# The key unit first, x and its weights in three pieces, dummy multiplications ahead of them

## What was changed

The key unit becomes unit 0, and the queries units 1 to 4. x (all 274 columns) and the key unit's weights are loaded in pieces of a quarter, a quarter and a half of the contraction. The key unit writes banks 4 and 5, which no other unit of this stage uses, and the sums for its heads go to banks 6 and 7. TensorE multiplies a matrix of ones by itself 18 times before the first piece and 4 times before each of the other two. The key unit's results are read after unit 1, when the norm's factors are there.

```diff
-QUERIES = (0, 1, 3, 4)
-U_K, U_V = 2, 5
+QUERIES = (1, 2, 3, 4)
+U_K, U_V = 0, 5
...
+PIECES = (slice(0, KT // 4), slice(KT // 4, KT // 2), slice(KT // 2, KT))
...
-            for h in range(HALVES):
-                ks = slice(HK * h, HK * (h + 1))
-                sp.dma_start(x[:, ks, :], io["x"][:, ks, :]).then_inc(x_in[h], 16)
-                if h == 0:
+            for i, ks in enumerate(PIECES):
+                sp.dma_start(x[:, ks, :], io["x"][:, ks, :]).then_inc(x_in[i], 16)
+                if i == 0:
                     sp.dma_start(small[:, :], io["small"]).then_inc(small_in, 16)
-                for r in range(2 * h, 2 * h + 2):
-                    cols = slice(r * UW // QUARTERS, (r + 1) * UW // QUARTERS)
-                    sp.dma_start(raw[:, 0, cols], io["first"][r]).then_inc(first_in[r], 16)
+                cols = slice(ks.start * UW // KT, ks.stop * UW // KT)
+                sp.dma_start(raw[:, 0, cols], io[f"first{i}"]).then_inc(first_in[i], 16)
...
-                if n == 1:
-                    sp.dma_start(x_halo[:, :, :], io["x_halo"]).then_inc(halo_in, 16)
...
-            def first_unit():
...
+            def keep_awake(times):
+
+                for _ in range(times):
+                    pe.matmul(banks[:, 7, 0:P], ones[:, :], ones[:, :], start=True, stop=True)
...
             def key_unit():
 
-                load_wait(U_K)
-                pe.wait_ge(bank_read, BANK_READS[U_K - 2])
-                pe.wait_ge(halo_ready, 1)
-                for k in range(KT):
-                    for t in range(2):
-                        mm = pe.matmul(pair(U_K)[:, t, 0:XC], block_of(U_K, 2 * k + t), xw[:, k, :],
-                                       start=(k == 0), stop=(k == KT - 1))
+                pe.wait_ge(consts, 2)
+                keep_awake(18)
+                for i, ks in enumerate(PIECES):
+                    if i:
+                        keep_awake(4)
+                    pe.wait_ge(first_in[i], 16)
+                    for k in range(ks.start, ks.stop):
+                        pe.wait_ge(xw_ready, k + 1)
+                        for t in range(2):
+                            mm = pe.matmul(banks[:, 4 + t, 0:XC], block_of(U_K, 2 * k + t), xw[:, k, :],
+                                           start=(k == 0), stop=(k == KT - 1))
                 mm.then_inc(unit_done, 1)
...
-                    if n >= 2:
+                    if n >= 3:
 
                         pe.wait_ge(bank_read, BANK_READS[n - 2])
...
-                    mm = pe.matmul(banks[:, 4 + t, 0:XC], blockones[:, :], k_sq[:, t, :], start=True, stop=True)
+                    mm = pe.matmul(banks[:, 6 + t, 0:XC], blockones[:, :], k_sq[:, t, :], start=True, stop=True)
...
-                if half == 2 * U_K + 3:
+                if half == 5:
                     key_sums()
...
-                read(n)
-                if n == U_K:
+                if n == 1:
+                    token_inverses()
+                    read(U_K)
+                if n != U_K:
+                    read(n)
+                if n == 1:
                     normalize()
```

More of the change, by code:

```diff
@@ L115 @@
 PARTS = counts(("h", "c", "b", "gc", "ga"))
-HALVES, QUARTERS = 2, 4
-HK, QK = KT // HALVES, KT // QUARTERS
+PIECES = (slice(0, KT // 4), slice(KT // 4, KT // 2), slice(KT // 2, KT))
+HK = KT // 2
 ATT = 6
@@ L170, in build @@
         raw = sb("raw", [P, RAW, UW])
-        [x, x_halo, xw, x_sq], [merged, merged_parts], [hid_parts, hid_s] = overlay(
-            [("x", [P, KT, MC], F32), ("x_halo", [P, KT, HALO], F32), ("xw", [P, KT, XC], F32), ("x_sq", [P, KT, XC], F32)],
+        [x, xw, x_sq], [merged, merged_parts], [hid_parts, hid_s] = overlay(
+            [("x", [P, KT, XC], F32), ("xw", [P, KT, XC], F32), ("x_sq", [P, KT, XC], F32)],
             [("merged", [P, KT, TC], F32), ("merged_parts", [P, KT, 2, OWN], F32R)],
@@ L211, in build @@
         scores = banks[:, 4:6, :].rearrange("p b (h k) -> p (b h) k", k=2 * P)
-        x_in, halo_in = [sem(f"x_in{h}") for h in range(HALVES)], sem("halo_in")
+        x_in = [sem(f"x_in{i}") for i in range(len(PIECES))]
         small_in, cache_in = sem("small_in"), sem("cache_in")
         w_in = [sem(f"w_in{i}") for i in range(RAW)]
-        first_in = [sem(f"first_in{h}") for h in range(QUARTERS)]
+        first_in = [sem(f"first_in{i}") for i in range(len(PIECES))]
         zeroed = sem("zeroed")
         consts, masks, xw_ready, x_tm_in = sem("consts"), sem("masks"), sem("xw_ready"), sem("x_tm_in")
-        halo_ready = sem("halo_ready")
         w_hi, w_lo = sem("w_hi"), sem("w_lo")
@@ L372, in v_unit @@
                 mm.then_inc(unit_done, 1)
-            def first_unit():
-                for k in range(KT):
-                    if k % QK == 0:
-                        pe.wait_ge(first_in[k // QK], 16)
-                    pe.wait_ge(xw_ready, k + 1)
-                    for t in range(2):
-                        mm = pe.matmul(pair(0)[:, t, 0:MC], block_of(0, 2 * k + t), xw[:, k, S0:],
-                                       start=(k == 0), stop=(k == KT - 1))
-                mm.then_inc(unit_done, 1)
-            def key_unit():
-                load_wait(U_K)
-                pe.wait_ge(bank_read, BANK_READS[U_K - 2])
-                pe.wait_ge(halo_ready, 1)
-                for k in range(KT):
-                    for t in range(2):
-                        mm = pe.matmul(pair(U_K)[:, t, 0:XC], block_of(U_K, 2 * k + t), xw[:, k, :],
-                                       start=(k == 0), stop=(k == KT - 1))
+            def keep_awake(times):
+                for _ in range(times):
+                    pe.matmul(banks[:, 7, 0:P], ones[:, :], ones[:, :], start=True, stop=True)
+            def key_unit():
+                pe.wait_ge(consts, 2)
[9 more added lines that the diff above has]
+                                           start=(k == 0), stop=(k == KT - 1))
                 mm.then_inc(unit_done, 1)
@@ L546, in x_sums @@
                 pe.wait_ge(consts, 8)
-                pe.wait_ge(x_ss_step, 6)
+                pe.wait_ge(x_ss_step, 3)
                 pe.matmul(banks[:, 7, 0:XC], ones[:, :], x_ss[:, :], start=True, stop=True).then_inc(ss1_done, 1)
@@ L668, in _ @@
                             v_unit()
-                    elif n == 0:
-                        if t == 0:
-                            first_unit()
                     elif kind == "k":
@@ L723, in _ @@
             act.activation(spare[:, 0:1], eps[:, :], ACT.Sqrt)
[L724 to L729, removed]
+            for i, ks in enumerate(PIECES):
+                act.wait_ge(x_in[i], 16)
+                act.activation(x_sq[:, ks, :], x[:, ks, :], ACT.Square).then_inc(x_sq_done, 1)
             def token_roots():
@@ L824, in between @@
                 n, t = divmod(half, 2)
-                if half == 3:
-                    token_roots()
-                if half == 2 * U_K + 3:
+                if half == 5:
                     act.wait_ge(heads_sum, 1)
-                    act.activation(k_root[:, :, :], banks[:, 4:6, 0:XC], ACT.Sqrt, bias=eps[:, :], scale=1.0 / HD)\
+                    act.activation(k_root[:, :, :], banks[:, 6:8, 0:XC], ACT.Sqrt, bias=eps[:, :], scale=1.0 / HD)\
                         .then_inc(heads_root, 1)
@@ L880, in _ @@
                 between(2 * n)
-                read(n)
-                if n == U_K + 1:
+                if n == 1:
+                    token_roots()
+                    read(U_K)
+                if n != U_K:
+                    read(n)
+                if n == 2:
                     act.wait_ge(xn_ready, 1)
@@ L917, in _, with fold @@
             dve.tensor_scalar(half_conv[:, :], small[:, SMALL["conv"]], 0.5, None, ALU.mult).then_inc(masks, 1)
[L919 to L923, removed]
+            def fold():
+                dve.wait_ge(x_sq_done, len(PIECES))
+                for step, width in ((1, HK), (2, HK // 2)):
+                    dve.tensor_tensor(x_sq[:, 0:width, :], x_sq[:, 0:width, :], x_sq[:, width:2 * width, :], ALU.add)\
@@ L924, in fold @@
                         .then_inc(x_ss_step, 1)
[L925 to L941, removed]
@@ L942, in _ @@
-            fold(slice(0, HALO), 3)
+                    dve.wait_ge(x_ss_step, step)
+                sample = slice(S0, S0 + DEC_T)
+                first, second = (x_sq[:, k, sample].unsqueeze(1).broadcast_to([P, P // DEC_T, DEC_T]) for k in range(2))
+                dve.tensor_tensor(x_rep[:, :].rearrange("p (r c) -> p r c", c=DEC_T), first, second, ALU.add)
+                dve.tensor_tensor(x_ss[:, :], x_sq[:, 0, :], x_sq[:, 1, :], ALU.add).then_inc(x_ss_step, 1)
+            for i, ks in enumerate(PIECES):
+                dve.wait_ge(x_in[i], 16)
+                for k in range(ks.start, ks.stop):
+                    dve.tensor_scalar(xw[:, k, :], x[:, k, :], small_col("norm_mix", k), None, ALU.mult).then_inc(xw_ready, 1)
@@ L944, in token_inverses @@
+            fold()
```

(17 more changed lines are left out.)

## The computation

```python
xn = rmsnorm(x)
[h | B | C | q | k | v | g_conv | g_attn] = xn @ w_in     # 1024 x (3*1024 + 1024 + 256 + 256 + 2*1024)
q, k = rmsnorm of each head of 64
y_c = B * causal_depthwise_conv3(C * h)
y_a = sliding_window_attention(q, k, v, sinks)            # own chunk of 64 and the 128 tokens before it
x = x + (sigmoid(g_conv) * y_c + sigmoid(g_attn) * y_a) @ w_out
x = x + (silu(rmsnorm(x) @ w_gate) * (rmsnorm(x) @ w_up)) @ w_down
```

## Where the time went without the edit

| | |
|---|---|
| time, median of 3 runs | 288.99 us (288.89 to 289.53) |
| profiled execution, its own time | 289.12 us |
| its span, slowest core (core 3) | 287.3 us |
| spans of the 8 cores | 285.5 to 287.3 us |
| TensorE busy (PE) | 278.3 us, 97% of the span |
| VectorE busy (DVE) | 203.7 us, 71% |
| ScalarE busy (ACT) | 164.0 us, 57% |
| moved by DMA | 69.52 MB, mean 242 GB/s |

### Its profile

One profiled execution on the slowest core, in us unless ns is written; L12 is line 12 of the kernel. 1 busy time (PEld: TensorE's weight loads), 2 busy tenths in 40 slices (PEclk: granted clock), 3 DMA queues, 4 the chain that ended last, 5 costly groups with the idle time before them and its releaser, 6 DMA issues.

```text
span 287.3 us, 6562 instructions; the slowest of 8 cores (285.5 to 287.3 us)
## 1 busy us (share of the span) xinstructions
PE 278.3 (97%) x2838; PEld 243.3 (85%) x2838; DVE 203.7 (71%) x261; ACT 164.0 (57%) x222; POOL 7.4 (3%) x26
## 2 busy tenths in 40 slices
PE   2889999999999999999999999999999999999996
PEld 2878989998999998999878888888888888888885
DVE  1362299799898997898998937777675855936731
ACT  3030566685948376948876946564666656815410
POOL 4000010000000000001200000000000000000000
PEclk9999999999999999999999999999999999999999
DMA  6999995998667547477168289896969699289701
GB/s 146 311 333 333 346 340 222 286 324 282 205 242 237 205 157 281 148 257 262 70 211 270 107 249 336 283 292 205 327 221 295 245 290 363 124 252 333 237 4 46
DMA packets 12123, 69.52 MB, mean 242 GB/s; under 512 B 1832, under 2 KB 2880, under 8 KB 4160
## 3 DMA queue, kind: packets, MB, share of 16 engines
q1 hardware_dynamic: 12096, 69.12, 71.8%
HBM read 68.15 MB, written 0.97 MB: 241 GB/s over the span
## 4 chain that ended last, share of the span: by engine, by line
PE 92%; DMA 4%; SPq 1%; DVE 1%; issue 0%
PE banks L412 20%; PE banks L459 13%; PE banks L467 12%; PE banks L461 12%; PE banks L460 12%; PE banks L414 8%; DMA x_halo<-in_x_halo 4%; PE banks L404 3%; PE banks L392 3%; PE banks L370 2%; PE banks L636 1%; PE banks L622 1%; PE banks L601 1%; PE banks L445 1%; SPq L272 1%; DVE xw L940 1%
## 5 line engine op out<-in xcount | busy, mean ns | idle before, releaser
L913 DVE TENSOR_TENSOR w_parts<-raw,w_parts 128x2048 fp32r<-128x2048 f32 x57 | 130.2, 2298 | 13.4 <-ACT w_parts L720 13.4
L720 ACT ACTIVATE w_parts<-raw 128x2048 fp32r<-128x2048 f32 x57 | 109.3, 1919 | 48.9 <-DMA raw<-in_w 47.0
L412 PE MATMUL banks<-xn_parts,w_parts 128*128 128x292 f32 x320 | 80.7, 343 | 0.0
L414 PE MATMUL banks<-xn_parts,w_parts 128*128 128x146 f32 x320 | 73.8, 230 | 0.0
L412 PEld LDWEIGHTS banks<-xn_parts,w_parts 128*128 128x128 f32 x320 | 60.2, 188 | 2.3 <-issue 2.1
L414 PEld LDWEIGHTS banks<-xn_parts,w_parts 128*128 128x128 f32 x320 | 61.1, 191 | 0.0
L459 PE MATMUL banks<-w_parts,x_parts 128*128 128x512 f32 x88 | 35.6, 405 | 0.0
L461 PE MATMUL banks<-w_parts,x_parts 128*128 128x512 f32 x88 | 34.4, 391 | 0.0
L460 PE MATMUL banks<-w_parts,x_parts 128*128 128x512 f32 x88 | 34.3, 390 | 0.0
L467 PEld LDWEIGHTS banks<-raw,x_s 128*32 128x32 f32 x704 | 20.6, 110 | 2.2 <-issue 2.2
L467 PE MATMUL banks<-raw,x_s 128*32 128x128 f32 x704 | 22.2, 273 | 0.0
(11 more groups left out here) (174 smaller groups left out, 312.8 us busy)
## 6 DMA issues: line engine op xcount, KB each, us to landing
raw<-in_w SPq DMA_DIRECT2D x62, 1024.0 KB, 9.3
raw<-in_first SPq DMA_DIRECT2D x4, 256.0 KB, 6.3
x_tm<-in_x_tm SPq DMA_DIRECT2D x1, 640.0 KB, 9.1
x<-in_x SPq DMA_DIRECT2D x2, 292.0 KB, 5.2
x_halo<-in_x_halo SPq DMA_DIRECT2D x1, 512.0 KB, 11.9
out_y<-y SPq DMA_DIRECT2D x2, 256.0 KB, 2.6
keys_s<-in_cache_k SPq DMA_DIRECT2D x1, 128.0 KB
cache_v<-in_cache_v SPq DMA_DIRECT2D x1, 128.0 KB
```

The costliest lines, as they stand in the source:

```text
L412: pe.matmul(out[:, 0:2 * width], block_of(n, i, 0), parts[:, k, :, :].rearrange("p e c -> p (e c)"), start=first, stop=last, skip_group_ch ...
L414: return pe.matmul(out[:, 0:width], block_of(n, i, 1), parts[:, k, 0, :], start=False, stop=last, skip_group_check=True)
L720: act.activation(w_parts[:, m % SLOTS, 0, :], raw[:, n % RAW, :], ACT.Copy).then_inc(w_hi, 1)
L913: dve.tensor_tensor(w_parts[:, m % SLOTS, 1, :], raw[:, n % RAW, :], w_parts[:, m % SLOTS, 0, :].bitcast(F32), ALU.subtract).then_inc(w_lo, 1)
```

## On the chip

The kernel now needs 0.74% more time.

The kernel became slower: 291.26 us (median of 4 runs, 290.53 to 292.02), against 289.08 us for the kernel before on the same chip. The ratio is 1.0074, 95% interval 1.0052 to 1.0095, or about 2.1 us more. In the profiled execution the slowest core is now core 1, with a span of 290.2 us; before it was core 3 with 287.3 us.

A forecast was written before the change was run, and what follows sets the result against it. TensorE bound by data and half-speed passes, then its own queue: key unit to 17.2 us, queries and x sums to 26.6, 8.80 us more to the V unit at 35.4, 1.6 us earlier, mostly kept: 287.4 us (285.6 to 288.7).

The forecast's parts named there:

- The key unit ends at about 17.2 us: Start of the kernel: 2,120 KB land at about 13.0 us, then 0.4 us of scaling and half of 7.66 us.
- The dummies have TensorE at full speed by then and cost little: Key unit's pieces: the 18 dummies and four before each later piece fall into waits for data; no size given.
- The sums for the keys' heads come at 26.6 us: After the key unit: two query units (4.2 us each) and the x sums (1.0 us) end at 26.6, before 28.18 us.
- The 8.80 us from there to the V unit, unit 5, are unchanged: Two query units and the key sums keep their 8.80 us; the V unit begins at 35.4 us, 1.6 us earlier.
- What is saved ahead of the V unit mostly reaches the end: V unit to the end: TensorE was busy 224.92 of 227.30 us from 60 us on, so the saving mostly stays.
- The strongest way to the other side: First two pieces at half rate, held up by queued dummies; key unit ends near 20 us, 290.2 us; slower: chance 0.11.

## Looking back

### Why the prediction was wrong

It forecast 287.4 us (285.6 to 288.7), faster with a chance of 0.77; the kernel took 291.26 us, slower than the 289.08 us before.

The main cause of the measured outcome is one line of VectorE's order that moved with the units' numbers: the reciprocal of the keys' roots (3.57 us) and the keys' scaling came ahead of the last query's read instead of behind it. (The line is among those that the diff leaves out: `if half == 2 * (U_K + 2) + 1`, which was 9, the second half of unit 4, became `if half == 7`, the second half of unit 3.) So GpSimd's copy of the sample queries came late, TensorE idled 1.36 us behind the V unit (1.3 to 1.4 us on each of the eight cores), and on some cores the granted clock then went to its lower level, which cost 1.5 to 1.9 us more. With that line alone put back the changed kernel took 288.98 us, ratio 0.9992 to the kernel before; with that line alone moved in the kernel before, that one took 293.87 us, ratio 1.0165.

Point by point:

- *The key unit ends at about 17.2 us, since its data land at about 13.0 us.* Held: 17.34 us on the slowest core, in part by luck. The last piece's multiplications began at 13.38 us, which is the forecast's 13.0 us and 0.4 us for the scaling; but the last piece of x had landed at 11.82 us and was scaled by 13.01 us, and what the multiplications waited for was the last weights.
- *The dummies have TensorE at full speed by then and cost little.* Held nearly: the first eight passes of the key unit took 265 ns each and the last sixteen 248 ns, against 239 ns for such a pass in the kernel before; the dummies ended 0.34 us before the first piece could start. What the kernel would take without them was not tried.
- *The sums for the keys' heads come at 26.6 us.* Held: 26.09 us.
- *The 8.80 us from there to the V unit, unit 5, are unchanged, so it begins at 35.4 us.* This is the step that failed first. TensorE was through with the queries at 35.13 us, but the V unit began at 36.90 us on the slowest core. The forecast took TensorE's own queue for the only bound. The V unit also needs unit 3 read, since it writes the same banks. That read waits for ScalarE's squares of the unit, and on ScalarE these stood behind the split of unit 6, which waited for a transfer that landed at 33.98 us. Before, the read was done by 35.31 us and TensorE arrived at 36.98 us, so the order cost nothing. With that read put ahead of the split, as well as the reciprocal back, the V unit began at 35.04 us and the kernel took 288.10 us, ratio 0.9956 to the kernel before.
- *What is saved ahead of the V unit mostly reaches the end.* This failed as well. The sum never looked at the work between the V unit and unit 6, for which the moved reciprocal matters: 1.36 us of new wait, and the clock behind it. From the first multiplication of unit 6 on, cores with the full clock took 241.1 to 241.7 us, against 241.1 to 241.2 us before, so apart from the clock most of the loss lies ahead of it. With both waits gone the step holds only in part: on the slowest core the V unit began 1.94 us earlier than before and the span was 0.9 us shorter; by the ratio the time fell by 1.3 us.
- *The strongest way to the other side* was named wrongly too: half the rate in the first two pieces, with 290.2 us. The kernel did get slower, but those pieces ran almost at full rate (265 ns a pass).

That the idle time, and not the dummies, brought the clock down is shown from both sides. With six more multiplications of ones, the dummies, filling the wait, and the copy as late as ever, the clock stayed up in nine of ten runs (289.90 us). Without any dummies, in the kernel before with the one line moved, it fell on five to eight cores in each of four runs. What decides on which cores it falls is not shown. The Trainium skill, "TensorE: Matmul & The Clock Gate", section "What's actually happening", says that TensorE's clock gate follows how busy TensorE has recently been. The trace agrees in part: on core 1 of the changed kernel the granted clock was 1.00 ahead of the wait and 0.63 on average in the 3.6 us that began 0.96 us behind it, while on core 0 the same wait of 1.36 us left it at 1.00.

Why GpSimd's copy took 2.29 us and not 0.29 us: it was issued 0.15 us after VectorE began a split that reads two tensors (2.28 us), and it ended 0.16 us after that split; beside the reciprocal, which reads one tensor, the same copy took 0.29 us. The Trainium skill, "SBUF — State Buffer", section "Who interferes with whom", says that a VectorE instruction with two inputs in SBUF contends with a GpSimd instruction that reads SBUF. The three traces with 2.29 us beside such a split, and the three with 0.29 us beside a reciprocal, agree.

### What to carry to other kernels

When units are renumbered, list for every engine what stands ahead of each read in its own order, not only what the bound engine does: one wait came from an order that had been harmless as long as TensorE arrived later, the other from a line that moved ahead of a read with the numbers. If the step ahead of a read can wait for a transfer, or is long, the read goes first. A short wait of a busy TensorE may cost more than its length (here 1.36 us, and 1.5 to 1.9 us more where the clock fell), and the slowest of the eight cores sets the time: look at the granted clock behind every new wait, core by core.

### What the runs showed of the hardware

- In the changed kernel the clock fell behind 1.36 us of idle TensorE followed by 0.96 us of passes one or two columns wide, on some cores and not on others, with the same program and the same wait. With the reciprocal put back behind the last query's read, 1.53 us of idle time ahead of the V unit, with that unit's passes of 64 and 256 columns behind it, left core 1's mean clock at 1.000. In the profiled execution of the kernel before, the narrow sums without idle time ahead of them left it at 1.00 on all cores. But in two timed runs of the kernel before, of 290.34 and 290.16 us, one core each had a mean of 0.994 as well; what went ahead of that is not known.
- A fall cost 1.5 to 1.9 us on the changed kernel's cores. In the kernel before with the reciprocal taken one unit earlier, where the wait was 1.2 to 2.2 us by core, the clock stood at the lower level for some 7 us on two cores, and from unit 6 on these took 243.9 and 244.2 us, against 241.1 to 241.2 us at the full clock. The length of the wait did not tell which core falls: cores with 1.86, 2.12 and 2.21 us kept the full clock, and one with 1.24 us did not.
- At the start of the kernel before, the granted clock reads 1.00 while passes took 266 ns, against 135 ns one unit later; so that column alone doesn't tell the rate of the first microseconds.
